# Delta net in a two-block kernel: negated keys and queries as one stationary, one product with the state, results in two PSUM banks in turn

**Profile.** The page is one execution under the profiler, slowest core; times in us unless marked ns, Lnnn a source line. Parts: engine busy times, 40 slices in busy tenths (PEclk is TensorE's granted clock), DMA queues, the critical chain, the costliest instruction groups (busy, mean ns, idle before and its releaser), DMA issues.

```text
span 2734.5 us, 47648 instructions
## 1 busy us (share of the span) xinstructions
PE 2590.8 (95%) x18759; PEld 2315.0 (85%) x18759; DVE 1150.0 (42%) x2015; ACT 980.2 (36%) x1744; POOL 1323.5 (48%) x790
## 2 busy tenths in 40 slices
PE   8988999999997999999899898999999989999999
PEld 7957999999994999999878688788777767788887
DVE  6874421125687432122667544202566613320210
ACT  4344422223435332222456321433555542321221
POOL 4762765568574466566744310223111155564562
PEclk9999999999998999999899899999999999999999
DMA  5210222322220122232313000312111142232322
GB/s 159 78 47 17 92 80 79 104 81 89 94 64 30 34 91 84 94 98 69 100 58 112 17 2 17 93 62 64 53 47 47 47 162 78 76 108 93 92 92 77
DMA packets 175678, 203.93 MB, mean 75 GB/s; under 512 B 6436, under 2 KB 160647, under 8 KB 175255
## 3 DMA queue, kind: packets, MB, share of 16 engines
q1 hardware_dynamic: 172176, 199.57, 22.6%
q10 hardware_dynamic: 3334, 2.06, 0.3%
HBM read 193.23 MB, written 8.39 MB: 74 GB/s over the span
## 4 chain that ended last, share of the span: by engine, by line
PE 80%; POOL 5%; issue 4%; DVE 3%; ACT 2%; POOLq 2%; DVEq 1%; DMA 1%; SPq 0%; ACTq 0%
PE ps L739 17%; PE ps L740 17%; PE ps L741 17%; PE ps L1620 7%; POOL wlo L2941 4%; PE ps L990 3%; PE ps L1489 3%; POOLq L2986 2%; PE ps L1471 1%; PE ps L1434 1%; POOL conv L2984 1%; PE ps L1213 1%; PE ps L1459 1%; PE ps L1247 1%; PE ps L1450 1%
## 5 line engine op out<-in xcount | busy, mean ns | idle before, releaser
L2941 POOL TENSOR_TENSOR wlo<-wraw,whi 128x1024 fp32r<-128x1024 f32 x364 | 875.4, 2426 | 894.3 <-ACT whi L1704 894.1
L739 PE MATMUL ps<-hn_hi,whi 128*128 128x264 f32 (+1 forms) x2752 | 889.1, 323 | 22.1 <-POOL wlo L2941 9.7
L740 PE MATMUL ps<-hn_lo,whi 128*128 128x264 f32 (+1 forms) x2752 | 876.9, 319 | 0.0
L741 PE MATMUL ps<-hn_hi,wlo 128*128 128x264 f32 (+1 forms) x2752 | 875.5, 318 | 0.0
L739 PEld LDWEIGHTS ps<-hn_hi,whi 128*128 128x128 f32 x2752 | 521.6, 190 | 60.3 <-issue 18.8
L741 PEld LDWEIGHTS ps<-hn_hi,wlo 128*128 128x128 f32 x2752 | 520.9, 189 | 35.6
L740 PEld LDWEIGHTS ps<-hn_lo,whi 128*128 128x128 f32 x2752 | 521.9, 190 | 31.6
L1704 ACT CAST whi<-wraw 128x2048 fp32r<-128x2048 f32 x182 | 346.6, 1904 | 556.1 <-PE ps L741 380.9
L739 PE MATMUL ps<-ff_hi,whi 128*128 128x264 f32 x704 | 201.0, 285 | 4.1 <-POOL wlo L2941 4.1
L741 PE MATMUL ps<-ff_hi,wlo 128*128 128x264 f32 x704 | 200.3, 285 | 0.0
L740 PE MATMUL ps<-ff_lo,whi 128*128 128x264 f32 x704 | 199.9, 284 | 0.0
(11 more groups left out here) (489 smaller groups left out, 4301.3 us busy)
## 6 DMA issues: line engine op xcount, KB each, us to landing
wraw<-in_w_in SPq DMA_DIRECT2D x54, 1024.0 KB, 5.3
wraw<-in_w_gate_up SPq DMA_DIRECT2D x44, 1024.0 KB, 5.1
wraw<-in_w_up SPq DMA_DIRECT2D x16, 1024.0 KB, 5.4
wraw<-in_w_down SPq DMA_DIRECT2D x16, 1024.0 KB, 5.0
wraw<-in_w_out SPq DMA_DIRECT2D x12, 1024.0 KB, 5.1
wraw<-in_w_down SPq DMA_DIRECT2D x16, 768.0 KB, 4.4
wraw<-in_w_down SPq DMA_DIRECT2D x16, 640.0 KB, 4.0
gate_dram<-gate_out SPq DMA_DIRECT2D x16, 256.0 KB, 2.1
```

Of the source, the lines that this page charges most:

```text
L739: nc.tensor.matmul(dst, whi[:, slot, c:c + P], rhs_hi, start=start, stop=False)
L740: nc.tensor.matmul(dst, whi[:, slot, c:c + P], rhs_lo, start=False, stop=False)
L741: return nc.tensor.matmul(dst, wlo[:, slot, c:c + P], rhs_hi, start=False, stop=stop)
L2941: last = nc.gpsimd.tensor_tensor(wlo[:, slot, part], wraw[:, slot, part], whi[:, slot, part].bitcast(F32), ALU.subtract)
```

**Timings so far.**

| what | value |
|---|---|
| time, median of 3 runs | 2745.92 us (2742.92 to 2750.82) |
| span of the profiled execution | 2734.5 us |
| PE busy | 2590.8 us (95%) |
| PEld busy | 2315.0 us (85%) |
| DVE busy | 1150.0 us (42%) |
| ACT busy | 980.2 us (36%) |
| POOL busy | 1323.5 us (48%) |
| chain that ended last, by engine | PE 80%, POOL 5%, issue 4%, DVE 3%, ACT 2% |

**Reference program.**

```python
def chunk_gated_delta_rule(q, k, v, g, beta):
    ...
    u = lax.linalg.triangular_solve(t_mat, vb, left_side=True, lower=True)
    w = lax.linalg.triangular_solve(t_mat, kb * jnp.exp(gc)[..., None], left_side=True, lower=True)
    qk = jnp.einsum('nbhid,nbhjd->nbhij', q, k) * decay
    q_dec = q * jnp.exp(gc)[..., None]
    k_end = k * jnp.exp(gc[..., -1:] - gc)[..., None]
    ...
    def step(state, inp):
        qd, ke, u_c, w_c, qk_c, gl = inp
        v_new = u_c - jnp.einsum('bhcd,bhde->bhce', w_c, state)
        o = jnp.einsum('bhcd,bhde->bhce', qd, state) + jnp.einsum('bhij,bhje->bhie', qk_c, v_new)
        state = state * gl[..., None, None] + jnp.einsum('bhcd,bhce->bhde', ke, v_new)
        return state, o
```

**Patch.** The weighted, negated keys of a chunk and its queries (copied by GpSimd) lie side by side in one tile `keys_queries`, 128 columns for a head and a chunk. One product of it with the state gives the keys' part in one half of the partitions and the queries' part in the other; the inverse times values is added to the keys' half afterwards. Pieces use banks 4 and 6 in turn, and the wait for the previous piece's copies becomes one for the piece before that. `q_col` is written with the halves swapped, and ScalarE reads the query part from the other half. The tiles `dw_t` and `dvn` move from the weight buffer (`wraw`) to the place of `x2`, which has been stored to DRAM; so the wait of one weight panel for `oa_done` goes.

```diff
--- before.py
+++ after.py
@@ -297,10 +297,8 @@
             put(n, [P, DN_HEADS, CHUNK], tmp + 2048 * i) for i, n in enumerate(
                 ("a_t", "dx", "dp", "dx_t0", "dx_t1", "dqk0")))
         dx_t = (dx_t0, dx_t1)
-        dw_t = put("dw_t", [P, DN_HEADS, 2, CHUNK], wraw_at)
-        dvn = put("dvn", [P, DN_HEADS, P], wraw_at + 4096)
-        dw_last = put("dw_last", [P, DN_HEADS, 2, CHUNK], work + 16384)
-        dvn_last = put("dvn_last", [P, DN_HEADS, P], work + 16384 + 4096)
+        keys_queries = put("keys_queries", [P, DN_HEADS, 2, P], scratch)
+        dvn = put("dvn", [P, DN_HEADS, P], scratch + 8192)
         dqk = (dqk0, put("dqk1", [P, DN_HEADS, CHUNK], wraw_at + 8192))
         junk_o = put("junk_o", [P, HG, P], wraw_at + 14336)
         o_scaled = put("o_scaled", [P, 2, HG, P], wraw_at + 10240)
...
@@ -515,11 +513,8 @@
         def tile(t):
             return slice(P * t, P * (t + 1))
 
-        def dw_of(t):
-            return dw_last if t == NT2 - 1 else dw_t
-
-        def dvn_of(t):
-            return dvn_last if t == NT2 - 1 else dvn
+        def piece_bank(k):
+            return 4 + 2 * (k % 2)
 
         def by_head(bank):
             return ps[:, bank, :].rearrange("p (h n) -> p h n", h=HG)
@@ -674,8 +669,6 @@
             sp.wait_ge(x2_ready, KD)
             sp.dma_start(x2_dram, x2).then_inc(x2_moved, 16)
             for j in range(4):
-                if j == 2:
-                    sp.wait_ge(oa_done, 12)
                 if j == 3:
                     sp.wait_ge(sq_o_ready, 2)
                 panel(N0 + PN_Z + j, j % 2, w_in_2[:, :, C_Z + PW * j:C_Z + PW * (j + 1)])
@@ -1234,24 +1227,19 @@
                 r = half_rows(ch)
                 pe.wait_ge(dw_ready, t + 1)
                 pe.wait_ge(tr_read, 24)
+                pe.wait_ge(queries_ready, t + 1)
                 pe.wait_ge(state_ready, max(2, k + 1))
-                if k:
-                    pe.wait_ge(vn_ready, k)
-                    pe.wait_ge(oi_ready, k)
+                if k >= 2:
+                    pe.wait_ge(oi_ready, k - 1)
                 for j in range(HG):
                     hh = HG * g + j
-                    nc.tensor.matmul(ps[r, 4, tile(j)], dx_t[t % 2][r, hh, :], v_tok2[r, t, hh, :],
+                    nc.tensor.matmul(ps[:, piece_bank(k), tile(j)], keys_queries[:, hh, ch, :], state[:, hh, :],
                                      start=(j == 0), stop=False, skip_group_check=True)
                 for j in range(HG):
                     hh = HG * g + j
-                    last = nc.tensor.matmul(ps[r, 4, tile(j)], dw_of(t)[:, hh, ch, :], state[:, hh, :],
+                    last = nc.tensor.matmul(ps[r, piece_bank(k), tile(j)], dx_t[t % 2][r, hh, :], v_tok2[r, t, hh, :],
                                             start=False, stop=True, skip_group_check=True)
                 last.then_inc(vn_done, 1)
-                for j in range(HG):
-                    hh = HG * g + j
-                    last = nc.tensor.matmul(ps[r, 6, tile(j)], qkv[:, hh, P * t + CHUNK * ch:P * t + CHUNK * (ch + 1)],
-                                            state[:, hh, :], start=True, stop=True)
-                last.then_inc(oi_done, 1)
 
             def state_products(k, t, ch, g):
 
...
@@ -1992,7 +1980,9 @@
                     nc.scalar.activation(w_col.rearrange(flat), g_w.rearrange(flat), ACT.Exp)
                     nc.scalar.activation(ke_col.rearrange(flat), g_e.rearrange(flat), ACT.Exp)
                     nc.scalar.activation(row_b.rearrange(flat), key_ln.rearrange(flat), ACT.Exp, scale=-0.5)
-                    nc.scalar.activation(q_col.rearrange(flat), g_cum.rearrange(flat), ACT.Exp)
+                    for ch in range(2):
+                        nc.scalar.activation(q_col.rearrange(flat)[half_rows(1 - ch), :],
+                                             g_cum.rearrange(flat)[half_rows(ch), :], ACT.Exp)
                     nc.scalar.activation(g_last.rearrange("p c t h -> p (c t h)"), ps[:, 6, 2 * NC:4 * NC], ACT.Exp)
                     act.drain().then_inc(col_exps, 1)
             swish(23)
@@ -2009,22 +1999,22 @@
 
                 act.wait_ge(dw_done, t + 1)
                 if t == 0:
+                    act.wait_ge(x2_moved, 16)
                     act.wait_ge(w_split, Z0 + 1 + 3)
                 for ch in range(2):
-                    last = nc.scalar.mul(dw_of(t)[:, :, ch, :], blocks_of(ch, 0, DN_HEADS), -1.0)
+                    last = nc.scalar.mul(keys_queries[:, :, ch, half_rows(ch)], blocks_of(ch, 0, DN_HEADS), -1.0)
                 last.then_inc(dw_ready, 1)
 
             def values_out(k, t, ch, g):
 
-                r, heads = half_rows(ch), slice(HG * g, HG * (g + 1))
+                r, other, heads = half_rows(ch), half_rows(1 - ch), slice(HG * g, HG * (g + 1))
                 act.wait_ge(vn_done, k + 1)
-                nc.scalar.copy(dvn_of(t)[r, heads, :], by_head(4)[r, :, :]).then_inc(vn_ready, 1)
-                act.wait_ge(oi_done, k + 1)
+                nc.scalar.copy(dvn[r, heads, :], by_head(piece_bank(k))[r, :, :]).then_inc(vn_ready, 1)
                 if k >= 2:
                     act.wait_ge(o_added, k - 1)
                 for j in range(HG):
-                    last = nc.scalar.activation(o_scaled[r, k % 2, j, :], ps[r, 6, tile(j)], ACT.Copy,
-                                                scale=q_col[r, t, HG * g + j:HG * g + j + 1])
+                    last = nc.scalar.activation(o_scaled[r, k % 2, j, :], ps[other, piece_bank(k), tile(j)], ACT.Copy,
+                                                scale=q_col[other, t, HG * g + j:HG * g + j + 1])
                 last.then_inc(oi_ready, 1)
 
             def out_squares(t, r, heads, added):
@@ -3088,6 +3078,18 @@
                 pool.drain()
                 nc.gpsimd.tensor_tensor(x, wide(eye64, [P, DN_HEADS, CHUNK], 1), x, ALU.subtract).then_inc(xt0_ready, 1)
 
+            def queries(t):
+
+                if t == 0:
+                    pool.wait_ge(x2_moved, 16)
+                    pool.wait_ge(silu_done, DN_HEADS + 2)
+                else:
+                    pool.wait_ge(vn_done, 4 * t)
+                for ch in range(2):
+                    own = slice(P * t + CHUNK * ch, P * t + CHUNK * (ch + 1))
+                    last = nc.gpsimd.tensor_copy(keys_queries[:, :, ch, half_rows(1 - ch)], qkv[:, 0:DN_HEADS, own])
+                last.then_inc(queries_ready, 1)
+
             def end_keys(t):
                 pool.wait_ge(dw_done, t + 1)
                 nc.gpsimd.tensor_tensor(k_tok[:, t, :, :], k_tok[:, t, :, :], wide(ke_col[:, t, :], [P, DN_HEADS, P], 2),
@@ -3101,6 +3103,7 @@
                 lower(N0 + pn + 2, pn % 2)
             for t in range(NT2):
                 first_inverse(t)
+                queries(t)
                 if t + 1 < NT2:
                     decay_parts(t + 1)
                 end_keys(t)
```

More of the change, by code:

```diff
@@ L450, in hybrid_blocks @@
         vn_done = sem("vn_done")
-        oi_done = sem("oi_done")
+        queries_ready = sem("queries_ready")
         vn_ready = sem("vn_ready")
@@ L1263, in state_products @@
                     hh = HG * g + j
-                    last = nc.tensor.matmul(ps[:, 5, tile(j)], k_tok[r, t, hh, :], dvn_of(t)[r, hh, :], start=True, stop=True)
+                    last = nc.tensor.matmul(ps[:, 5, tile(j)], k_tok[r, t, hh, :], dvn[r, hh, :], start=True, stop=True)
                 last.then_inc(s_done, 1)
@@ L1275, in out_products @@
                     hh = HG * g + j
-                    last = nc.tensor.matmul(ps[r, 7, tile(j)], dqk[t % 2][r, hh, :], dvn_of(t)[r, hh, :], start=True, stop=True)
+                    last = nc.tensor.matmul(ps[r, 7, tile(j)], dqk[t % 2][r, hh, :], dvn[r, hh, :], start=True, stop=True)
                 last.then_inc(oa_done, 1)
```

**Estimate beforehand.** The prediction took TensorE's back-to-back products to bound the delta-net stretch. Savings of 13.9 - 1.0 + 1.3 - 1.0 = 13.2 us, from 2745.92 us before, gave 2733 us, between 2726 and 2741 us.

**Outcome.** About level: a run takes 0.24% less time than it did.

| set | changed kernel, median | kernel before, median | ratio (95% interval) |
|---|---|---|---|
| first, 16 executions | 2735.65 us | 2740.86 us | 0.9976 (0.9965 to 0.9987) |

By the ratio that is 6.6 us (0.0024 x 2741) less than before, and the interval runs from 3.6 to 9.6 us; the two medians lie 5.2 us apart. Forecast were 2733 us, 13 us less than the 2745.92 us of before that were known then; those three executions are among the 16.

The account below looks back on a forecast made before the run.

Parts of the forecast that it names:

- the slow time at the heads of the tiles: At each tile's first piece, at half clock: slow time stays about as long, so 0.87 us is counted there too.
- faster by over 0.3%: Whole kernel: the predicted outcome class, chance 0.78, against 0.18 for within 0.3% and 0.04 for slower.
- The group's size: Queries-with-state products on TensorE's chain: removing 0.87 us in each of 16 pieces saves 13.9 us.
- wide stationary's cost: State product with 128 columns: 1.08 us against 1.02 us, about 0.06 us a piece, 1 us in all, comes back.
- The last tile's wait for ScalarE's scaled outputs: Last tile, second piece, 1709.7 to 1711.0 us: with two banks in turn this 1.3 us wait goes.
- The 1 us given back at the end of the stretch: Very end of the delta-net stretch: ScalarE's squares and roots run level with TensorE's fills, costing about 1 us.
- The way to end slower: GpSimd's query copies stretch VectorE's 12.8 us by half in three tiles, 19 us, giving 2752 us; slower had chance 0.04.
- VectorE as the new limit in a tile's third and fourth pieces: Milder miss: those pieces only turn into a wait for VectorE's masks, leaving about 8 us; no separate chance given.

**Why the prediction was right in direction and cause, and its gain was half missing in the first timings.**

**The main cause.** The queries' product with the state stood on TensorE's chain, and its removal is the gain. With that product taken out of the kernel before and nothing else changed, whole tiles of the delta net went from 47.9 to 44.5 us and the kernel took 2729.35 us, ratio 0.9949 (0.9930 to 0.9967). The change's own tiles at the same clock took 44.5 to 44.8 us. Time x mean clock, an estimate of the time at the full clock, fell from about 2657 us to 2643 to 2646 us, by 10 to 15 us, where 13.2 us were forecast. The wide stationary, GpSimd's copies and the second bank cost or save too little for these figures to tell.

**Why only 6.6 us showed at first.** The step that failed was that the slow time at the heads of the tiles, where TensorE runs at half clock, would stay about as long. In the two traces of before, the four tiles took 189 us with 26.5 us at half clock (granted 0.93 in each). In a first trace of the changed kernel they took 179.6 us with 37.8 us at half clock (0.87 in the third and last tile), in a second 183.7 us with 45 us (0.76 in the last): gains of 9.6 and 5.5 us in place of 13.2. At half clock work takes about twice as long, so the 11.3 us more of the first trace give back 5.6 us if TensorE works all through them, and less where it waits.

The mean clock of whole executions gives the size of the loss, but not its place. It was 0.9666 in the first timings of the changed kernel, against 0.9690 for before in a later set, and (0.9690 - 0.9666) x 2735 is 6.6 us, half of the 13.2 us. That the rest is just the 6.6 us measured is partly chance: in means the two kernels lay 7 to 8 us apart. In the traces the time at half clock also varied where the kernels do the same work: from 58 to 82 us in the first 1000 us, over three traces of the changed kernel. So how much of the first set's loss lay in the delta net is not shown. The same program in two further sets had clocks of 0.9703 and 0.9693 and ratios of 0.9937 (0.9920 to 0.9954) and 0.9939 (0.9918 to 0.9959), 17 us under before and so more than was forecast. The forecast of faster by over 0.3%, given 0.78, was missed by the first set (0.24%) and met by the other two. That the first median, 2735.65 us, lies within 3 us of the forecast 2733 us is luck in part: the forecast started from 2745.92 us for before, and with more executions before had 2740.86 us.

**What the clock costs at the heads of the tiles.** With spare products in the two waits that open each tile, 1.3 us for VectorE's scaled inverse and 1.2 us for ScalarE's copy of the keys, the clock of the three whole tiles went from 0.92 to 1.00, the tiles from 44.7 to 41.6 us, and the kernel from 2725.10 to 2714.17 us, though it did 40 products more. So those stops bring the slow clock of these tiles about. The Trainium skill, page "TensorE: Matmul & The Clock Gate", section "A second HAM failure mode: psum-queue depth-cycling", tells of a kernel where short idle moments between groups of products were enough to make the clock go back and forth; by the tiles' clocks here, 0.92 with the stops and 1.00 without them, the trace agrees.

**Point by point.**
- The group's size: 0.87 us a piece were counted, and three groups of 2.90 us became two of 2.10 us. Right, with the wide stationary's cost in it: 1.09 us for the joint product of keys and queries against 1.02 us for the keys alone, 0.07 us where 0.06 had been counted.
- The last tile's wait for ScalarE's scaled outputs, 1.3 us: it went. With one bank for all pieces it came back as 1.9 us. But in the trace after, the two pieces ran on at half clock without that pause, 7.9 us for both, and the following fill of the next projection began at half clock as well; before, the second piece ran at full clock. So its worth does not show in the length of that tile.
- The 1 us given back at the end of the stretch, where ScalarE's squares run level with the fills: mis-sized. In the trace after nothing waits there: the last fill starts at 1738.48 us and the transposes at 1744.18 us, 5.70 us, against 5.69 us before. It should have been 0.
- The way to end slower, GpSimd's copies stretching VectorE's work beside them: the copies took 0.61 us each, VectorE's masks 418 ns as before, and VectorE was busy for 22.4 us of a whole tile before and after. No price.
- VectorE as the new limit in a tile's third and fourth pieces: not seen; TensorE's waits for VectorE's masks are 2.7 us in all, before and after, and the first two tiles lost 3.2 and 3.4 us, near 4 x 0.80.

**What stays open.** Why the mean clock of one program differs from set to set (0.9666, 0.9703, 0.9693), and in which stretches the untraced executions lost or won it. Also why the last tile's slow stretch was longer in every trace without the queries' group (clock 0.85 to 0.89, once 0.76) and not in the two traces of before (0.93): it came also with the group merely left out, so the widened stationary and the copies are not needed for it, but what decides it was not isolated.

**What to carry to other kernels.**

A group of products on TensorE's chain was worth its length in the chain of waits here, but a gain of half a per cent can be halved or enlarged by the time that TensorE spends at half clock (6.6 and 17 us for one program, with 13.2 us forecast); so compare time x mean clock beside the times, and look at the granted clock stretch by stretch before looking for a wait. Where TensorE stops briefly at the head of each tile, those stops may cost more than twice their length: here two stops of 1.3 and 1.2 us cost 3.1 us a tile on top of their own 2.5 us, and filling them was worth 10.9 us, as against 14.8 us for the change itself in the same set of timings.

**What the runs showed of the hardware.**

- Two stops of 1.3 and 1.2 us with 2 us of products between them were followed by some 7 us at half clock at the head of each whole tile, and more in some; with the stops filled the clock of three tiles was 1.00.
- One program's mean clock differed between sets of executions (0.9666, 0.9703, 0.9693), and in its traces the first 1000 us held from 58 to 82 us at half clock.
- Half clock is no sign of idleness at that moment: in the changed kernel, from 1705.0 to 1712.5 us, TensorE was busy for 7.50 of 7.50 us at a granted 0.52.
- GpSimd copied 128x512 float32 in 612 ns.
